# VectorE's convolution accumulators in SBUF instead of PSUM, with the bias in the first tap

### Which function is being tuned?

```python
def conv_group(a_hist, a_new, conv_w, conv_b, ln_g, ln_b):
    ext = jnp.concatenate([a_hist, a_new], axis=1)
    y = lax.conv_general_dilated(ext, conv_w[:, None, :], ...)   # depthwise, 31 taps, 512 channels
    y = jax.nn.silu(layer_norm(y + conv_b, ln_g, ln_b))
    return y, ext[:, -(CONV_K - 1):]

def mixer_layer(x, ...):
    h = rms_norm(x, norm_g)
    u = h @ w_in
    a = u[..., :CONV_CH] * jax.nn.sigmoid(u[..., CONV_CH:2 * CONV_CH])
    c, new_conv = conv_group(conv_hist, a, ...)
    z, new_pool = pool_group(...)
    return x + jnp.concatenate([c, z], axis=-1) @ w_out, new_conv, new_pool
# trunk: x = mixer_layer(x); h = rms_norm(x, norm_ffn); x = x + (swiglu(h) or moe_swiglu(h))
```

### What was edited?

The sums of VectorE's blocks are kept in a new SBUF tile `acc`, which lies on slot 3 of `raw`. The first tap adds the bias. ScalarE still copies the two sample blocks that TensorE makes, but no others, and TensorE turns `acc` directly. The load into slot 3 (the second tile of the channel mixer) waits until `c_lo` of all three token blocks is made, and ScalarE's high part of that tile moves behind its last SiLU of the convolution, ahead of the copies of the turned activations (`act_hT`, `act_xT`). Some waits fall away.

```diff
+        acc = place("acc", NCB * TOK, offset=at["raw"] + 3 * TILE * 4)
@@ y_sb, y_all: views of ext become views of acc
+            return acc_sample(c) if i == 0 else acc_prompt(c)[:, (i - 1) * P:i * P]
@@ SyncE
-                if l == 0:
-                    for kind in "gu":
-                        sp_tile(sp, dense, kind, 0, 0)
-                else:
-                    for kind in ("g0", "g1"):
-                        sp_expert_tile(sp, MAIN[0], 0, kind)
+                for i in range(2):
+                    if i:
+                        sp.wait_ge(S["c_lo"], NTB * (l + 1))
+                    if l == 0:
+                        sp_tile(sp, dense, "gu"[i], 0, 0)
+                    else:
+                        sp_expert_tile(sp, MAIN[0], 0, f"g{i}")
                 if l == 0:
                     sp_dense(sp, dense)
@@ ScalarE
-                for c in range(NCB):
-                    ins = act.activation(y_sb(0, c), ps[:, 3, c * P:(c + 1) * P], ACT.Identity, bias=bias(c))
+                for c in range(2, NCB):
+                    ins = act.activation(acc_sample(c), ps[:, 3, c * P:(c + 1) * P], ACT.Identity, bias=bias(c))
                 ins.then_inc(S["y_ready"], 1)
...
                 gain_silu(0)
-                for i in range(2):
+
+                def early_hi(i):
                     if l == 0:
                         act_ffn_tile(act, dense, "gu"[i], 0)
                     else:
                         expert_hi(act, MAIN[0], i)
-                act.wait_ge(S["y_blk"], NTB * l + 1)
-                act.activation(ext[:, LN_ROWS:LN_ROWS + SEQ], ps[:, 4, 0:SEQ], ACT.Identity, bias=bias(0))
-                def prompt_y(c):
...
-                act.wait_ge(S["conv_step"], CONV_STEPS * l + PAIR_STEPS)
-                prompt_y(1)
-                prompt_y(2)
-                act.wait_ge(S["conv_step"], CONV_STEPS * (l + 1))
-                prompt_y(3).then_inc(S["y_ready"], 1)
+                early_hi(0)
                 act_square(act, n + 1, 0)
                 normalize(1)
                 normalize(2)
                 gain_silu(1)
                 gain_silu(2)
+                early_hi(1)
                 if l == 0:
                     act_hT(act, n + 1, 0)
@@ VectorE, conv
                         if sample:
-                            o, src = streams(ps[:, 3, c * P:(c + 1) * P]), c_sample(c, j, DSEQ)
+                            o, src = streams(acc_sample(c)), c_sample(c, j, DSEQ)
                         else:
-                            o = (ps[:, 4, 0:SEQ], ps[:, 2, 0:SEQ], ps[:, 2, SEQ:2 * SEQ], ps[:, 5, 0:SEQ])[c]
-                            src = cext(c)[:, j:j + SEQ]
+                            o, src = acc_prompt(c), cext(c)[:, j:j + SEQ]
...
                         if j == 0:
-                            ins = dve.tensor_scalar(o, src, w, None, ALU.mult)
+                            ins = dve.tensor_scalar(o, src, w, prm[:, C_CB + 4 * l + c:C_CB + 4 * l + c + 1],
+                                                    ALU.mult, ALU.add)
@@ VectorE, between the blocks of taps
-                dve.wait_ge(S["st_copied"], NST * l + 2)
-                dve.wait_ge(S["st_copied"], NST * l + NPST)
@@ TensorE
-                    pe.wait_ge(S["y_ready"], 2 * l + min(i, 1) + 1)
+                    if i == 0:
+                        pe.wait_ge(S["y_ready"], l + 1)
+                    elif i == 1:
+                        pe.wait_ge(S["conv_step"], CONV_STEPS * (l + 1))
...
-                pe.wait_ge(S["conv_a_done"], l + 1)
                 conv_samples(0)
```

More of the change, by code:

```diff
@@ L62 @@
 LN_BANK = [3, 2, 3]
-LN_ROWS = 1024
 LOGIT_ORDER = [0, 1, 2]
@@ L74 @@
 CONV_STEPS = 2 * TAPS + NCB * TAPS
-PAIR_STEPS = CONV_STEPS - 4
 def pst_stores(b):
@@ L241, in streams, with acc_sample, acc_prompt @@
             return ap.rearrange("p (s t) -> p s t", t=DSEQ)
+        def acc_sample(c):
+            return acc[:, c * P:(c + 1) * P]
+        def acc_prompt(c):
+            return acc[:, NCB * P + c * SEQ:NCB * P + (c + 1) * SEQ]
         def y_sb(i, c):
[L245 to L248, removed]
+            return acc_sample(c) if i == 0 else acc_prompt(c)[:, (i - 1) * P:i * P]
         def y_all(i):
             if i == 0:
-                four = ext[:, 0:NCB * CEXT].rearrange("p (c t) -> p c t", t=CEXT)
-                return four[:, :, CHIST + SEQ:CHIST + SEQ + P]
-            four = ext[:, LN_ROWS:LN_ROWS + NCB * SEQ].rearrange("p (c t) -> p c t", t=SEQ)
+                return acc[:, 0:NCB * P].rearrange("p (c t) -> p c t", t=P)
+            four = acc[:, NCB * P:].rearrange("p (c t) -> p c t", t=SEQ)
             return four[:, :, (i - 1) * P:i * P]
@@ L854, in _ @@
                         expert_hi(act, MAIN[0], i)
-                act.wait_ge(S["y_blk"], NTB * l + 1)
-                act.activation(ext[:, LN_ROWS:LN_ROWS + SEQ], ps[:, 4, 0:SEQ], ACT.Identity, bias=bias(0))
-                def prompt_y(c):
-                    o = LN_ROWS + c * SEQ
-                    src = ps[:, 5, 0:SEQ] if c == 3 else ps[:, 2, (c - 1) * SEQ:c * SEQ]
-                    return act.activation(ext[:, o:o + SEQ], src, ACT.Identity, bias=bias(c))
-                act.wait_ge(S["conv_step"], CONV_STEPS * l + PAIR_STEPS)
-                prompt_y(1)
-                prompt_y(2)
-                act.wait_ge(S["conv_step"], CONV_STEPS * (l + 1))
-                prompt_y(3).then_inc(S["y_ready"], 1)
+                early_hi(0)
                 act_square(act, n + 1, 0)
```

### What does the profiler show before the change?

The page is one execution under the profiler, slowest core; times in us unless marked ns, Lnnn a source line. Parts: engine busy times, 40 slices in busy tenths (PEclk is TensorE's granted clock), DMA queues, the critical chain, the costliest instruction groups (busy, mean ns, idle before and its releaser), DMA issues.

```text
span 1310.8 us, 15792 instructions
## 1 busy us (share of the span) xinstructions
PE 1282.5 (98%) x6218; PEld 1083.0 (83%) x6219; DVE 1002.6 (76%) x1054; ACT 805.0 (61%) x822; POOL 154.5 (12%) x173
## 2 busy tenths in 40 slices
PE   7999999999999999999999999999999999999996
PEld 7997888888888997887788888888888888888885
DVE  5997533333336798789988889889888888888895
ACT  6583433322234575568777777777777777777772
POOL 1581200000001474310000000000000000000120
PEclk9999999999999999999999999999999999999998
DMA  9335796334242125599999999999999999999991
GB/s 306 116 115 185 293 410 211 128 128 128 97 140 76 66 68 203 177 404 389 392 396 388 393 396 386 376 392 384 389 370 387 392 364 394 385 369 376 392 388 55
DMA packets 180704, 373.73 MB, mean 285 GB/s; under 512 B 7172, under 2 KB 60868, under 8 KB 180630
## 3 DMA queue, kind: packets, MB, share of 16 engines
q1 hardware_dynamic: 169062, 336.31, 70.5%
q0 software_dynamic: 9344, 34.26, 6.8%
q10 hardware_dynamic: 2224, 2.18, 0.5%
HBM read 345.89 MB, written 26.82 MB: 284 GB/s over the span
## 4 chain that ended last, share of the span: by engine, by line
PE 91%; DVE 4%; DMA 3%; ACT 2%; issue 1%; SPq 0%; ACTq 0%; DVEq 0%
PE ps L356 28%; PE ps L358 28%; PE ps L357 28%; PE ps L1816 2%; DVE w_lo L333 2%; PE ps L1615 1%; DMA raw<-in_moe_w_down 1%; DMA raw<-in_moe_w_gate 1%; ACT w_hi L685 1%; PE ps L1496 1%; PE ps L1566 1%; DMA ext<-in_norm_mix 0%; PE ps L1762 0%; PE ps L1647 0%; PE ps L1523 0%
## 5 line engine op out<-in xcount | busy, mean ns | idle before, releaser
L333 DVE TENSOR_TENSOR w_lo<-raw,w_hi 128x2048 fp32r<-128x2048 f32 x306 | 698.9, 2290 | 129.7 <-ACT w_hi L685 75.4
L685 ACT ACTIVATE w_hi<-raw 128x2048 fp32r<-128x2048 f32 x264 | 505.9, 1918 | 146.1 <-PE ps L358 126.9
L356 PE MATMUL ps<-w_hi,xT_hi 128*128 128x512 f32 x704 | 279.8, 397 | 0.5 <-DVE xT_lo L1127 0.5
L358 PE MATMUL ps<-w_hi,xT_lo 128*128 128x512 f32 x704 | 274.9, 390 | 0.0
L357 PE MATMUL ps<-w_lo,xT_hi 128*128 128x512 f32 x704 | 274.2, 389 | 0.0
L358 PEld LDWEIGHTS ps<-w_hi,xT_lo 128*128 128x128 f32 x704 | 132.1, 188 | 28.7
L356 PEld LDWEIGHTS ps<-w_hi,xT_hi 128*128 128x128 f32 x704 | 132.2, 188 | 26.5 <-DVE xT_lo L1127 0.7
L357 PEld LDWEIGHTS ps<-w_lo,xT_hi 128*128 128x128 f32 x704 | 132.4, 188 | 26.1
L356 PE MATMUL ps<-w_hi,a_hi 128*128 128x512 f32 x360 | 141.5, 393 | 0.0
L358 PE MATMUL ps<-w_hi,a_lo 128*128 128x512 f32 x360 | 140.3, 390 | 0.0
L357 PE MATMUL ps<-w_lo,a_hi 128*128 128x512 f32 x360 | 140.1, 389 | 0.0
(11 more groups left out here) (209 smaller groups left out, 1495.3 us busy)
## 6 DMA issues: line engine op xcount, KB each, us to landing
raw<-in_moe_w_down SPq DMA_DIRECT2D x88, 1024.0 KB, 8.2
raw<-in_moe_w_gate SPq DMA_DIRECT2D x80, 1024.0 KB, 8.2
raw<-in_moe_w_up SPq DMA_DIRECT2D x80, 1024.0 KB, 8.2
x_rows<-ext POOLq DMA_DIRECT2D x6, 2048.0 KB, 25.4
raw<-in_w_in SPq DMA_DIRECT2D x11, 1024.0 KB, 7.6
raw<-in_dense_w_gate SPq DMA_DIRECT2D x11, 1024.0 KB, 5.5
raw<-in_dense_w_up SPq DMA_DIRECT2D x11, 1024.0 KB, 5.3
raw<-in_dense_w_down SPq DMA_DIRECT2D x11, 1024.0 KB, 5.8
```

The costliest lines, as they stand in the source:

```text
L333: dve.tensor_tensor(slot(w_lo, s), slot(raw, s), slot(w_hi, s).bitcast(F32), ALU.subtract)\
L356: pe.matmul(out, lh, rh, start=start, stop=False)
L358: return pe.matmul(out, ll, rh, start=False, stop=stop)
L685: act.activation(slot(w_hi, s), slot(raw, s), ACT.Copy).then_inc(hi_ready[s], 1)
```

### How fast was the old version?

| what | value |
|---|---|
| time, median of 3 | 1313.67 us |
| profiled execution, span | 1310.8 us |
| PE busy | 1282.5 us (98%) |
| DVE busy | 1002.6 us (76%) |
| ACT busy | 805.0 us (61%) |
| convolution steps on VectorE, `ps`, 128x256 f32 | x120, 482 ns each |
| convolution steps on VectorE, `ps`, 128x128 f32 | x60, 354 ns each |
| VectorE multiply-multiply with all operands in SBUF, 128x1024 f32 (line 1004) | x9, 1280 ns each |
| VectorE, one operand in PSUM, to `a_lo`, 128x384 (line 1245) | x4, 603 ns each |
| high part of one weight tile on ScalarE (line 329) | x52, 1916 ns each |
| low part of one weight tile on VectorE, 128x2048 (line 333) | x306, 2290 ns each |

### What did the forecast say?

The prediction took TensorE (98% busy) to bound the kernel. Net losses of 5.4 us in layer 0 and 6.6 in layer 1 took 1313.7 to 1325.7; it predicted 1325.5 us, range 1319 to 1332.

### Faster or slower?

The kernel now needs 5.3% more time.

The kernel after takes 1383.8 us (median, 1382.5 to 1385.0) against 1313.6: 5.3% slower, ratio 1.0531 with a 95% interval of 1.0516 to 1.0546. That is 70 us lost, where 12 were forecast.

What follows compares the result with a forecast made beforehand.

Steps and rivals of the forecast that it cites:

- the table shows no sign: VectorE's taps: 128x256 with PSUM 482 ns, 128x1024 wholly in SBUF 1280, same fixed part, so no faster taps in SBUF.
- the last turns stand behind TensorE's own product: Convolution's end: taps end at 108.30, product at 109.5, so shorter SBUF steps would not bring `c_lo` about 6 us earlier.
- Steps in SBUF are slower while GpSimd works: VectorE's steps: named as one possible way to a longer time, with no size; slower overall had chance 0.91.
- The late tile: Slot 3's load, issued after the last `c_lo`, stalls TensorE: 5.4 us lost net in layer 0, 6.6 in layer 1.
- a risk: TensorE's clock might fall in a stall of 7 us, making the time longer; no size given.
- The copies: 1.5 us gained per layer up to `c_lo`: TensorE's 1.66 us wait for three copies goes, samples' four copies become two.

### Why was the prediction wrong?

The main cause of the measured outcome is that VectorE and GpSimd exclude each other during the taps once a tap's sum lies in SBUF: a later tap then has two tensor inputs in SBUF, and a first tap reads from SBUF and writes to SBUF. With GpSimd's operations cut to one column the kernel after took 1330.7 us instead of 1383.8: 53.1 of the 70.2 us. The same cut in the kernel before changed nothing (1313.7 against 1313.2 us in the same comparison). With the later taps' sum read from PSUM and written to SBUF, first taps written to PSUM and GpSimd untouched, the kernel took 1330.3 us; with the sum read from SBUF and the later taps written to PSUM, 1383.4 (one run each). The first taps are no small part of it: the first three of layer 0 took 13.0 us instead of 1.0, of 28.4 us by which the last tap came later.

The Trainium skill states this in "SBUF — State Buffer", section "Who interferes with whom": a VectorE instruction with two SBUF inputs contends with a GpSimd instruction that reads SBUF, and one with at most one SBUF input, outside the modes that use both ports, does not. This case's runs agree on both halves (612 and 476 ns for the steps). The Trainium skill counts `tensor_scalar` there among the operations that can take both ports, when its operands allow it. The first taps agree: written to SBUF with GpSimd cut down, 128x256 takes 65 ns more than 128x128 (409 and 344), 0.5 ns for each further element, and written to PSUM 132 ns more (542 and 410), 1.0 ns for each: into SBUF they ran at twice the rate.

**The step that failed: VectorE's taps were taken to last as long in SBUF as in PSUM, whatever GpSimd does ("the table shows no sign").** The prediction held a 128x256 step with PSUM (482 ns) against a 128x1024 step wholly in SBUF (1280 ns), found the same fixed part, and let the taps end where they did. The comparison was right and answered the wrong question: the 128x1024 steps ran at times when no tensor operation of GpSimd did. What was never asked is what GpSimd does during the taps. The profile before had the first half of the answer: GpSimd is busy for 33.3 of the 50 us from 60 to 110, and for 13.8 of the 14 us from 36 to 50, under taps that it did not disturb then. It also had one case of the exclusion, in layer 1, under an instruction of VectorE with both inputs in SBUF:

```profile
529.84 2.28 DVE L333 TENSOR_TENSOR w_lo<-raw,w_hi 128x2048 fp32r<-128x2048 f32 x1
```

```profile
530.00 2.53 POOL L1953 TENSOR_TENSOR stat<-stat,mhalf 128x1 f32<-128x1 f32 x1 [14.75 <-DVE stat L993]
```

GpSimd's operation has the median length 0.55 us in that run; this one, begun 0.16 us after VectorE's, ended 0.4 us after it. So the claim that the last turns stand behind TensorE's own product and not behind the taps held only with 1.2 us to spare (taps ended at 108.3, the product at 109.5). The taps grew by 28.0 us in layer 0 and 25.7 in layer 1, counted from the first tap to the last.

"Steps in SBUF are slower while GpSimd works" was in the text, as a way to a longer time without a price. It was the main effect.

**The late tile: right mechanism, the clock behind it left out.** The prediction said that the load behind the last `c_lo` (the low part of the convolution's output) and the high part ahead of ScalarE's copies would stall TensorE once in each layer, 5.4 + 6.6 = 12 us net of some 3 us gained, so 15 without the gain. (Its working is off by 0.1 us in layer 0, where the terms add up to 136.1, and in layer 1 it allows 5.8 us for the landing instead of 5.5.) With that part alone in the kernel before the loss was 19.1 us (ratio 1.0143, 1.0126 to 1.016); with the copies gone too and GpSimd cut down it was 17.4 (1.0131, 1.0114 to 1.0148). With the tile alone the stalls were 6.7 us in layer 0 and 7.0 in layer 1, read from the lag behind the kernel before. The rest is the clock behind them: after a stretch in which TensorE was busy 1.1 of 8 us, its granted clock was 0.51 for the next 3 us, and the lag grew by another 1.7 us; in layer 1 the clock was 0.56 on average for 10.6 us, and the lag grew by another 4.5. The prediction named this only as a risk, without a price.

**The copies: gain sized too large.** Foreseen were some 3 us, 1.5 per layer, from the wait for the prompt's three copies and a shorter chain of the samples. With the copies gone and GpSimd cut down, the stretch from the end of TensorE's product to the end of the last `c_lo` took 11.1 us instead of 12.2, in either layer. The samples' part gave nothing: from the first tap to the end of that product layer 0 took 72.4 us in both. So 1.1 us per layer; the two runs just named differ by 1.7 us (four runs each, 1331.7 to 1333.7 and 1330.1 to 1331.5). The wait of 3.3 us in all for the prompt's copies did go from the list of waits; TensorE instead waited 3.3 us in four places for the normalized block (0.9 us in two places before), since VectorE takes the moments only after its residual addition.

**The clock in the kernel after.** TensorE was busy for 53 of the 75 us from 62 to 137 in layer 0, and its granted clock averaged 0.84 there, with 0.63 in the stretch from 79 to 90 that follows 17 us with 8.8 busy. Before, it was 1.00 throughout. Its share can be estimated from TensorE's busy time: 1301.6 us in the kernel after, 1287.7 with GpSimd cut down, for the same 6218 matmuls. So of the 51.4 us between these two profiled spans 13.9 are matmuls that ran slower and 37.5 are waits.

**What stays open.** Why VectorE kept GpSimd out for most of a row of 90 steps but let it in between single steps later was not tried. How the loss in the taps divides between GpSimd's low parts of weight tiles and its window sums was read from the trace of layer 0 only, not run: 18.5 us in the stretches with low parts (12.0, 2.1 and 4.4), 9.0 in the one with the windows.

### What carries over to other kernels?

Before an operand of VectorE is moved from PSUM to SBUF, count the tensor inputs of the instruction that would lie in SBUF, see whether an instruction with a single one would now also write to SBUF, and look at what GpSimd does in the same stretch. In this case both forms made the two engines wait for each other, and neither a mean duration nor a row from a quiet stretch showed it. Where the sum was read from PSUM and written to SBUF, the taps lost nothing (476 ns against 482). Where a forecast has TensorE idle for several microseconds, price the lower clock behind it too: here 1.7 us behind one stall of 7 us and 4.5 behind the other.

### What was not expected of the hardware?

Which engine loses differs from stretch to stretch. In one row of 90 steps without a gap VectorE lost nothing (27.7 us with GpSimd at work and with it cut down, 27.4 with the sums in PSUM), while an operation of GpSimd on a single column, 0.19 us elsewhere, was held for 25.6 us, and a window addition of 0.64 us for 16.0. Another operation on one column, begun 0.35 us into the same row, took only 0.31 us, so even that row did not shut GpSimd out entirely. In the rows of 39 and 28 steps it was VectorE that lost: 22.0 us instead of 15.4 and 16.0 instead of 11.6, one step of 4.8 us standing behind one low part, while GpSimd's operations took at most some 0.2 us longer than before. What sets the row of 90 apart was not tried; it takes two 128x128 steps and one 128x256 step in turn, the others 128x256 steps alone.
